# Trunk layer on eight cores: the order of the retention rotations, the queue of x, the place of the memory rows, the buffers of the memory probabilities and the loads of the kept rows

## What was changed

Retention: in each unit VectorE does update, norm and one half of a rotation (one of two destination rows, three operations) four times over, where it did a whole rotation, update, norm, a whole rotation, and three times update and norm. ScalarE squares a step's output before it copies the state, where it did so after. Start: all x tiles are loaded from ScalarE's queue, ahead of its first square. Memory: the rows and their gain are loaded, squared, scaled and transposed within the last group of the differential attention, in other places of SBUF; the probabilities have two f32 and two bf16 buffers, the queries' transposes three instead of four, and scores follow their queries by 3 tiles instead of 4. WOut: the first kept row tile is loaded after the last memory transpose, the next two after Out2, and tile t+3 from ScalarE's queue as soon as tile t was added. Of the diff (the numbers of the queries' transposes in TensorE's wait, the waits of Out2, TH's places and the calls are left out):

```diff
         k = self.k
-        for t in range(4):
-            e.dma_start(out=k.X[:, t, :], in_=k.dr["x"][t * 128:(t + 1) * 128, :]).then_inc(k.sem(f"c_x{t // 2}"), 16)
         e.dma_start(out=k.gain, in_=k.dr["g_ffn1"]).then_inc(k.sem("n_gain0"), 16)
-        for t in range(4, NT):
-            e.dma_start(out=k.X[:, t, :], in_=k.dr["x"][t * 128:(t + 1) * 128, :]).then_inc(k.sem(f"c_x{t // 2}"), 16)
         e.dma_start(out=self.LAM, in_=k.dr["lam"]).then_inc(k.sem("c_lam"), 16)
...
         e.memset(k.small[:, 6:7], math.pi / 2).then_inc(k.sem("c_pi"), 1)
+
+    def act(self, e):
+        k = self.k
+        for t in range(NT):
+            e.dma_start(out=k.X[:, t, :], in_=k.dr["x"][t * 128:(t + 1) * 128, :]).then_inc(k.sem(f"c_x{t // 2}"), 16)
...
         k, n = self.k, v * 4 + ci
+        e.wait_ge(k.sem("r_a"), n + 1)
+        e.activation(self.JK[n % 2], k.ps[4 + n % 2], AF.Square, accum_out=self.sss[:, ci:ci + 1]).then_inc(k.sem("r_q"), 1)
         if not (v % 4 == 3 and ci == 3):
...
                          ).then_inc(k.sem("r_sb"), 1)
-        e.wait_ge(k.sem("r_a"), n + 1)
-        e.activation(self.JK[n % 2], k.ps[4 + n % 2], AF.Square, accum_out=self.sss[:, ci:ci + 1]).then_inc(k.sem("r_q"), 1)
...
             e.wait_ge(k.sem("t_sin"), 8)
-        e.wait_ge(k.sem("r_e"), u * 12 + 2 * i + 2)
-        e.drain()
-        e.tensor_tensor(T[0], self.RAW[:, 2 * i, :], C, ALU.mult)
-        e.tensor_tensor(T[1], self.RAW[:, 2 * i + 1, :], Sn, ALU.mult)
-        e.tensor_tensor(T[2], self.RAW[:, 2 * i + 1, :], C, ALU.mult)
-        e.tensor_tensor(T[3], self.RAW[:, 2 * i, :], Sn, ALU.mult)
-        if i == 1 and u > 0:
-            e.wait_ge(k.sem(f"r_kt{(u - 1) % 2}"), 32 * ((u - 1) // 2 + 1))
-        e.drain()
-        e.tensor_tensor(dst[:, 0, :], T[0], T[1], ALU.subtract)
-        e.tensor_tensor(dst[:, 1, :], T[2], T[3], ALU.add)
-        e.drain().then_inc(k.sem("r_rope"), 1)
+        if part == 0:
+            e.wait_ge(k.sem("r_e"), u * 12 + 2 * i + 2)
+            if i == 1 and u > 0:
+                e.wait_ge(k.sem(f"r_kt{(u - 1) % 2}"), 32 * ((u - 1) // 2 + 1))
+        first, second = T[2 * part], T[2 * part + 1]
+        e.tensor_tensor(first, self.RAW[:, 2 * i + part, :], C, ALU.mult)
+        e.tensor_tensor(second, self.RAW[:, 2 * i + 1 - part, :], Sn, ALU.mult)
+        e.drain()
+        e.tensor_tensor(dst[:, part, :], first, second, ALU.add if part else ALU.subtract)
+        if part == 1:
+            e.drain().then_inc(k.sem("r_rope"), 1)
...
                 self.masked(e, u - 1)
-            self.rope(e, u, 0)
-            if u > 0:
-                self.update(e, u - 1, 0)
-                self.normed(e, u - 1, 0)
-            self.rope(e, u, 1)
-            if u > 0:
-                for ci in range(1, 4):
-                    self.update(e, u - 1, ci)
-                    self.normed(e, u - 1, ci)
+            for i in range(2):
+                for part in range(2):
+                    if u > 0:
+                        self.update(e, u - 1, 2 * i + part)
+                        self.normed(e, u - 1, 2 * i + part)
+                    self.rope(e, u, i, part)
...
-    def act(self, e):
+    def act(self, e, mem):
         e.wait_ge(self.k.sem("o_m"), 32)
         for I in range(160):
+            if I == 126:
+                mem.act_rows(e)
             for a in range(2):
...
-    def dve(self, e):
+    def dve(self, e, mem):
         self.dve_init(e)
         for I in range(160):
+            if I == 128:
+                mem.dve_rows(e)
             if I >= 1 and self.last(I - 1):
...
                 mem.prefetch(e)
+            if I == 127:
+                mem.pool_rows(e)
             if I >= 1 and self.last(I - 1):
...
         for I in range(160):
+            if I == 120:
+                mem.sp_rows(e)
+            if I == 129:
+                mem.sp_turn_rows(e)
             if I >= 2 and self.last(I - 2):
...
                 self.turn(e, f[0], f[1])
-        mem.sp_rows(e)
+        mem.sp_gains(e)
         self.turn_out(e, 31)
...
         self.k = k
-        self.MR = [k.f32("X", 32768 + i * 4096, [128, 1024]) for i in range(2)]
-        self.MB = [k.bf("X", 40960 + i * 2048, [128, 1024]) for i in range(2)]
-        self.GM = k.f32("X", 45056, [128, 1024])
+        self.MR = [k.f32("AR", 20480 + i * 4096, [128, 1024]) for i in range(2)]
+        self.MB = [k.bf("AR", (18432, 4096)[i], [128, 1024]) for i in range(2)]
+        self.GM = k.f32("AR", 14336, [128, 1024])
         self.KB = [k.bf("X", 49152 + i * 1024, [128, 512]) for i in range(4)]
...
         self.QB = [k.bf("AR", 12288 + i * 2048, [128, 1024]) for i in range(2)]
-        self.MQT = [k.bf("AR", 16384 + i * 2048, [128, 8, 128]) for i in range(4)]
-        self.PF = k.f32("AR", 24576, [128, 1024])
-        self.PB = k.bf("AR", 28672, [128, 1024])
+        self.MQT = [k.bf("AR", 16384 + i * 2048, [128, 8, 128]) for i in range(3)]
+        self.PF = [k.f32("AR", (22528, 0)[i], [128, 1024]) for i in range(2)]
+        self.PB = [k.bf("AR", (28672, 26624)[i], [128, 1024]) for i in range(2)]
         self.VW = k.bf("W", 0, [128, 8, 1024])
...
         e.wait_ge(k.sem("m_qf"), t + 1)
-        if t > 0:
-            e.wait_ge(k.sem("m_pb"), t)
+        if t > 1:
+            e.wait_ge(k.sem("m_pb"), t - 1)
         for h in range(4):
             e.wait_ge(k.sem("m_s"), 4 * t + h // 2 * 2 + 2)
-            e.activation(self.PF[:, h * 256:h * 256 + 256], k.ps[6 + h // 2][:, h % 2 * 256:h % 2 * 256 + 256], AF.Exp,
+            e.activation(self.PF[t % 2][:, h * 256:h * 256 + 256], k.ps[6 + h // 2][:, h % 2 * 256:h % 2 * 256 + 256], AF.Exp,
                          scale=k.rs[:, 4 * t + h:4 * t + h + 1], accum_out=self.zz[t % 2][:, h:h + 1]).then_inc(k.sem("m_e"), 1)
     def act(self, e):
-        self.act_rows(e)
         for t in range(NT):
...
                 self.act_vals(e)
-            if t >= 4:
-                self.act_exp(e, t - 4)
-        for t in range(12, NT):
+            if t >= 3:
+                self.act_exp(e, t - 3)
+        for t in range(13, NT):
             self.act_exp(e, t)
...
         if t >= 2:
-            e.wait_ge(k.sem(f"m_qt{(t - 2) % 4}"), 16 * ((t - 2) // 4 + 1))
+            e.wait_ge(k.sem(f"m_qt{(t - 2) % 3}"), 16 * ((t - 2) // 3 + 1))
         for half in range(2):
...
         k = self.k
-        e.wait_ge(k.sem("m_g2"), 16)
-        e.tensor_tensor(self.GQK, self.G2[:, 0:256], self.G2[:, 256:512], ALU.mult)
         e.wait_ge(k.sem("m_gm"), 16)
...
         e.reciprocal(z, z)
-        if t > 0:
-            e.wait_ge(k.sem("m_bt"), 16 * t)
-        e.drain()
-        e.tensor_tensor(self.PB.rearrange("p (h c) -> p h c", h=4), self.PF.rearrange("p (h c) -> p h c", h=4),
+        if t > 1:
+            e.wait_ge(k.sem(f"m_bt{t % 2}"), 16 * (t // 2))
+        e.drain()
+        e.tensor_tensor(self.PB[t % 2].rearrange("p (h c) -> p h c", h=4), self.PF[t % 2].rearrange("p (h c) -> p h c", h=4),
                         z.to_broadcast([128, 4, 256]), ALU.mult).then_inc(k.sem("m_pb"), 1)
...
             self.dve_queries(e, t)
-            if t == 0:
-                self.dve_rows(e)
             if t == 1:
...
                         self.dve_folded(e, 2 * (t - 4) + i)
-                self.dve_probs(e, t - 4)
-        for t in range(12, NT):
+            if t >= 3:
+                self.dve_probs(e, t - 3)
+        for t in range(13, NT):
             self.dve_probs(e, t)
...
+    def pool_rows(self, e):
+        e.wait_ge(self.k.sem("m_ms"), 2)
+        self.factor(e, self.mss, 1.0 / D, EPS, "m_mf", "m_mf0", 1)
+
     def pool(self, e, out2):
...
         self.loads.start(e, 5)
-        e.wait_ge(k.sem("m_ms"), 2)
-        self.factor(e, self.mss, 1.0 / D, EPS, "m_mf", "m_mf0", 1)
         for t in range(NT):
...
         k = self.k
-        e.wait_ge(k.sem("x_cp"), 96)
+        e.wait_ge(k.sem("x_pv"), 120)
+        e.wait_ge(k.sem("d_qk"), 64)
         for mt in range(2):
             e.dma_start(out=self.MR[mt], in_=k.dr["mem"][mt * 128:(mt + 1) * 128, :]).then_inc(k.sem(f"m_in{mt}"), 16)
         e.dma_start(out=self.GM, in_=k.dr["g_mem"]).then_inc(k.sem("m_gm"), 16)
+
+    def sp_turn_rows(self, e):
+        k = self.k
+        for mt in range(2):
+            e.wait_ge(k.sem("m_mb"), mt + 1)
+            e.dma_start_transpose(out=self.MNT[:, :, mt * 128:(mt + 1) * 128], in_=self.MB[mt]).then_inc(k.sem("m_mt"), 16)
+
+    def sp_gains(self, e):
+        k = self.k
+        e.wait_ge(k.sem("x_cp"), 96)
         e.dma_start(out=self.G2, in_=k.dr["g_mqk"]).then_inc(k.sem("m_g2"), 16)
...
         e.wait_ge(k.sem("m_qb"), 2 * t + 2)
-        if t >= 4:
-            e.wait_ge(k.sem("m_s"), 4 * (t - 4) + 4)
-        e.dma_start_transpose(out=self.MQT[t % 4], in_=self.QB[t % 2]).then_inc(k.sem(f"m_qt{t % 4}"), 16)
+        if t >= 3:
+            e.wait_ge(k.sem("m_s"), 4 * (t - 3) + 4)
```

(61 more changed lines are left out.)

## What the kernel has to compute

```python
x = x + 0.5 * swiglu_a(rms(x))                       # d_ff 2816
h = rms(x);  z = h @ w_in
# A: retention, 4 heads, dk 256, dv 512: q and k rotated by position, then per block of rows
scores = (q @ k.T) * decay
o      = scores @ v + (q * q_dec) @ state
state  = state * c_dec + (k * k_dec).T @ v
ro     = rms(o) * silu(gate)
# B: differential attention, 8 heads, block-causal: softmax(s0) @ v - lam * softmax(s1) @ v
# C: memory attention, 4 heads of 256: mk, mv = rms(mem) @ w_kv; softmax(rms(q) @ rms(mk).T) @ mv
merged = g0 * (A @ w_a) + g1 * (B @ w_b) + g2 * (C @ w_c)   # g = sigmoid(gates)
x = x + merged @ w_out
x = x + 0.5 * swiglu_b(rms(x));  y = rms(x)
```

## Where the time went without the edit

| | |
|---|---|
| median of 3 | 2711.12 us |
| profiled execution | 2707.84 us |
| its span, slowest core | 2706.0 us |
| TensorE busy | 2353.6 us (87%) |
| VectorE, ScalarE, GpSimd busy | 1231.0, 864.7, 565.8 us |
| TensorE busy, granted clock, 560 to 1080 us (retention) | 425.23 of 520 us, 0.90 |
| the same, 1850 to 1950 us (end of memory attention) | 72.67 of 100 us, 0.81 |
| DMA engines busy, 0 to 90 us and 2150 to 2220 us | 1.01 and 0.88 |
| retention, VectorE: L817 with the norm, L801 of the rotation | 0.75, 0.69 us |
| SyncE's transposes of the first stage (L334), issued from | 33.28 us |

### Its profile

The page is one execution under the profiler, slowest core; times in us unless marked ns, Lnnn a source line. Parts: engine busy times, 40 slices in busy tenths (PEclk is TensorE's granted clock), DMA queues, the critical chain, the costliest instruction groups (busy, mean ns, idle before and its releaser), DMA issues.

```text
span 2706.0 us, 38779 instructions; the slowest of 8 cores (2689.9 to 2706.0 us)
## 1 busy us (share of the span) xinstructions
PE 2353.6 (87%) x12848; PEld 1116.2 (41%) x12848; DVE 1231.0 (45%) x1974; ACT 864.7 (32%) x1524; POOL 565.8 (21%) x862
## 2 busy tenths in 40 slices
PE   0899999988888887999788888669699969999998
PEld 0344444433333333454444444444344424444443
DVE  1664334654444444243566666545212245433446
ACT  1211111333333334121566666656321121111113
POOL 1100000201010111143455555222134310000002
PEclk9999999999988888999899999889799999999999
DMA  9712333633232322322412111648421286112203
GB/s 219 118 20 28 47 47 55 165 53 57 36 57 38 55 36 36 54 42 38 63 25 50 25 25 27 91 84 127 62 33 28 55 183 97 29 19 47 47 1 125
DMA packets 281247, 165.34 MB, mean 61 GB/s; under 512 B 196448, under 2 KB 271584, under 8 KB 280928
## 3 DMA queue, kind: packets, MB, share of 16 engines
q0 software_dynamic: 76032, 76.55, 19.6%
q1 hardware_dynamic: 205024, 86.33, 14.9%
HBM read 175.42 MB, written 16.78 MB: 71 GB/s over the span
## 4 chain that ended last, share of the span: by engine, by line
PE 65%; DVE 10%; DMA 6%; DVEq 5%; issue 4%; ACT 3%; POOL 3%; SPq 2%; ACTq 0%; POOLq 0%
PE pp L461 11%; PE pp L469 11%; PE pp L486 11%; PE pp L697 6%; PE pp L1804 4%; PE pp L942 4%; PE pp L1167 3%; PE pp L693 2%; PE pp L1825 2%; PE pp L1823 2%; PE pp L926 2%; DMA sb_AR<-xs 2%; DMA sb_HT<-sb_AR 1%; PE pp L1510 1%; DMA sb_X<-sb_AR 1%
## 5 line engine op out<-in xcount | busy, mean ns | idle before, releaser
L461 PE MATMUL pp<-sb_HT,sb_W 128*128 128x512 bf16 x1408 | 336.3, 382 | 70.1 <-DMA sb_HT<-sb_AR 67.7
L512 ACT ACTIVATE sb_AR<-pp 128x512 f32<-128x512 f32 x176 | 105.2, 598 | 792.6 <-PE pp L461 792.5
L469 PE MATMUL pp<-sb_HT,sb_W 128*128 128x512 bf16 x1408 | 334.6, 381 | 0.2 <-DVE sb_X L1922 0.2
L486 PE MATMUL pp<-sb_W,sb_MT 128*128 128x512 bf16 x1408 | 315.8, 379 | 5.0 <-DVE sb_X L552 2.7
L546 DVE TENSOR_TENSOR sb_MT<-sb_AR,pp 128x512 bf16<-128x512 f32 x176 | 121.0, 687 | 407.4 <-PE pp L469 405.8
L552 DVE SCALAR_TENSOR_TENSOR sb_X<-pp,sb_X 128x512 f32<-128x512 f32 x384 | 259.3, 690 | 53.2 <-PE pp L486 52.9
L1253 ACT ACTIVATE sb_W<-pp 128x1024 bf16<-128x1024 f32 (+1 forms) x320 | 265.0, 906 | 40.6 <-PE pp L1196 24.2
L697 PE MATMUL pp<-sb_W,sb_HT 128*128 128x512 bf16 x1024 | 253.2, 405 | 0.0
L461 PEld LDWEIGHTS pp<-sb_HT,sb_W 128*128 128x128 bf16 x1408 | 138.1, 98 | 238.8 <-issue 75.1
L1167 PE MATMUL pp<-sb_W,sb_HT 128*128 128x512 bf16 (+1 forms) x1024 | 196.2, 339 | 32.9 <-DVE sb_X L1292 14.4
L486 PEld LDWEIGHTS pp<-sb_W,sb_MT 128*128 128x128 bf16 x1408 | 135.6, 98 | 177.6 <-issue 19.5
(11 more groups left out here) (170 smaller groups left out, 3072.8 us busy)
## 6 DMA issues: line engine op xcount, KB each, us to landing
sb_W<-out POOLq DMA_DIRECT2D x16, 768.0 KB, 8.1
sb_W<-ffn_g POOLq DMA_DIRECT2D x10, 1024.0 KB, 9.4
sb_W<-ffn_u POOLq DMA_DIRECT2D x10, 1024.0 KB, 13.4
sb_W<-ffn_d POOLq DMA_DIRECT2D x10, 1024.0 KB, 9.7
sb_X<-x SPq DMA_DIRECT2D x16, 512.0 KB, 19.6
xs<-sb_X SPq DMA_DIRECT2D x16, 512.0 KB, 3.8
sb_AR<-xs SPq DMA_DIRECT2D x16, 512.0 KB, 5.1
y<-sb_MT SPq DMA_DIRECT2D x16, 512.0 KB, 2.6
```

The source lines that it names most:

```text
L461: ins = e.matmul(ps[u % 2], wg[:, kk, c * 128:(c + 1) * 128], k.HT[:, kk, tb * 512:(tb + 1) * 512], start=kk == 0, stop=kk == 7)
L469: ins = e.matmul(ps[2 + u % 2], wu[:, kk, c * 128:(c + 1) * 128], k.HT[:, kk, tb * 512:(tb + 1) * 512], start=kk == 0, stop=kk == 7)
L486: ins = e.matmul(ps[4 + o % 4], self.AT[p % 2][:, c, j // 2 * 128:(j // 2 + 1) * 128], wd[:, c, j % 2 * 512:(j % 2 + 1) * 512], start=c == ...
L512: e.activation(self.SG[u % 3], k.ps[u % 2], AF.Silu).then_inc(k.sem("f_sg"), 1)
```

## Forecast, written ahead of the run

TensorE, 87% busy, bounds the kernel, so only its waits and slow clock can be won. Terms of 105, 18, 12, 15 and 8 sum to 158 us; allowing for new transpose waits, forecast 2565 us, range 2535 to 2625.

## Measured

Faster: a run takes 6.1% less time than it did.

The kernel after takes 2545.72 us (median of 4) against 2711.86 us before, 166 us less; the ratio is 0.9389, 95% interval 0.9371 to 0.9408. The profiled execution took 2545.85 us, its span on the slowest core is 2543.8 us. In some executions of every kernel the cores of one die ran at a lower clock and took longer; the ratios leave these out, and the traces are of others.

What follows compares the result with a forecast made beforehand.

Steps and rivals of the forecast that it cites:

- Retention: In retention, half rotations between updates remove most of TensorE's 95.7 us copy wait: 85 us wait, 20 us clock, 105 us.
- Start: At the kernel's start, the first transposes no longer queue behind the x loads, so TensorE starts sooner: 18 us.
- Memory rows: Ahead of the memory keys, TensorE's 15.0 us wait goes, less some 3 us lost among the exponentials: 12 us.
- two probability buffers: In memory attention, about half of a 27.3 us TensorE wait goes, with some clock: 15 us.
- Kept rows: In WOut, loading kept rows three ahead removes a third of TensorE's 24.1 us wait: 8 us.
- The other side: In retention, update, square, norm, half rotation and copy run in series, about 9 us a step; time ends near 2725 us.

## Looking back

### Why the prediction was right, and where it was wrong

The time, 2545.72 us, is within the range (2535 to 2625 us), nearer its low end than the forecast of 2565 us. The main cause is the order of work in retention. With that part alone (half a rotation behind each update on VectorE, the square ahead of the copy of the state on ScalarE) the kernel took 2581.3 us against 2710.85 us, 130 of the 166 us.

- **Retention, forecast 105 us, measured 121.6 us in its stage.** That TensorE's wait for the state copy would nearly vanish was right: 95.7 us became 3.1 us. The sum took 85 us of wait and 20 us of clock. The first term held: TensorE's idle time in the stage fell from 90 to 9 us. The clock was the term that was too small: over the same matmuls TensorE's busy time fell by 32 to 40 us, as the granted clock rose from 0.90 to 0.99. The Trainium skill, "TensorE: Matmul & The Clock Gate", section "What's actually happening", has the clock at one of two levels, 1.2 or 2.4 GHz. The trace agrees: in the kernel after, eight matmuls took 3.57 us at 87.01 us, behind 4.95 us of waiting and at a granted clock of 0.50, and 1.89 us at 96.75 us at a clock of 1.00.
- **The reason was half of the truth.** I put the late copy down to the whole rotation between two updates. With the half rotations alone the kernel took 2713 to 2716 us, no gain at all; with the square ahead of the copy alone it took 2656.16 us, 55 us less; with both 130 us less. VectorE's loop from update to update had two long parts. One was 3.10 us of waiting for the norm's factor, since ScalarE squared only after it had copied; the other was the rotation. With both, the longest loop of a unit took 9.34 us; with one of them left a loop still takes 7.1 to 7.2 us, and TensorE wants a new copy every 4.54 us. Only with both gone does it fit, so the two gains don't add but depend on each other. The trace of before showed the first part too: VectorE stood idle 181.2 us ahead of the norm in this stage, and 21.0 us after the change.
- **Start, forecast 18 us, measured 2.3 us: this step failed.** It was right that the transposes would no longer queue behind x: the first was issued at 27.03 us instead of 33.28 us. That this would start TensorE 18 us sooner was wrong: it started at 60.6 us instead of 62.9 us. ScalarE issued x until 21.7 us ahead of its first square, and the DMA engines were full all the while (busy share 1.06 up to 60.5 us). When four of the squares ran between the loads of x, the first transpose was issued at 16.07 us and yet TensorE started no sooner, and on five of eight cores at over 70 us. When two of the weight loads were held back as well, it started at 47.8 to 56.5 us. So the DMA traffic sets the start. In the traces it does so through the transposes: the first matmul needs four of them, SyncE issues one behind the other, and one issue holds its queue for up to 16.73 us. The Trainium skill, "DMA: Bandwidth & Descriptors", section "Issuing engines are not separate DMA queues", says that transfers of all issuing engines run on the same 16 DMA engines and interleave there. The trace agrees: with x on a queue of its own the engines moved 14.70 MB in the first 65 us, at 226 GB/s, and before the change 14.39 MB, at 221 GB/s.
- **Memory rows, forecast 12 us, and two probability buffers, forecast 15 us.** Memory attention is 23.0 us shorter and differential attention, which now holds the squares of the rows, 3.0 us longer: 20 us net of 27. TensorE's waits ahead of the memory keys fell by 12.9 us; the earlier rows were not tried alone. The second buffer is worth 13 us: with one buffer in the kernel after it took 2558.85 us. It did not free the last tiles: they now wait 16.7 us for the transposes of the queries, in a stage where the DMA engines are busy 0.89 of the time.
- **Kept rows, forecast 8 us, measured 7.7 us in WOut.** TensorE's wait there fell from 24.1 to 15.7 us. This part was not tried alone.
- **The other side.** I had feared that update, square, norm, half rotation and copy would run one after another, so that the four steps of a unit cost 36 us instead of 34 us and the time ends near 2725 us. In the changed kernel the square is over when the update starts, so this did not come. With the half rotations alone something near it did, a loop of 7.12 us, and the kernel was no faster. The 2725 us does not come out of its own numbers: 2 us more in each of 16 units are 32 us, less the 53 us forecast for the other parts, which makes about 2690 us.

I lowered the sum of 158 us to 146 us for new waits on transposes. They came, 7.0 us in retention and 16.7 us in memory attention, and are within the differences of the stages above. The start gave 16 us less than forecast and the memory parts 7 us less. That the total is still 166 us is in part luck: retention gave 17 us more, and the output projection and FFN2 took 5.1 and 4.7 us less, which no term of mine held and no run explains.

### What to carry to other kernels

When TensorE waits for a value that goes round several engines, add up the whole loop between two updates, the waits of the engines that are not the bottleneck included, and compare it with TensorE's time between two uses. If two parts each make the loop too long, taking one away alone may give nothing (here 2713 us against 2711 us), so try them together before giving either up. On full DMA engines, ask what traffic is ahead of and beside the transfer that is waited for, and how many transfers must be issued in a row before it; here an earlier first issue and a queue of its own for the loads brought 2.3 us.

### What the runs showed of the hardware

- An issue that comes earlier can land later. With ScalarE's first four squares put between its loads of x, the first transpose was issued at 16.07 us instead of 27.03 us, yet TensorE's start moved on five of eight cores from about 60 us to over 70 us. TensorE needs four transposes first, and started 22.7 us behind the issue of the fourth instead of 7.3 us.
- The issue of a 128x1024 transpose held SyncE's queue for 1.74 us the first time and for 16.73 us the next, among the loads of x and of weights. Why a single issue takes that long was not tried.
- Loads held the engine that issued them and that also computes: with the DMA engines full, 16 loads of 512 KB kept ScalarE for 20.68 us ahead of its first square. The shortest issue took 0.41 us, the longest 3.18 us.

The start of ScalarE's queue and work in the kernel after:

```profile
1.06 20.68 ACTq L279 DMA_DIRECT2D sb_X<-x  x16
21.96 1.28 ACT L313 ACT_TABLE_LOAD   x1 [21.96 <-issue]
23.26 1.06 ACT L313 ACTIVATE sb_AR<-sb_X 128x1024 bf16<-128x1024 f32 x1
```
